# The low-rank product with both weight halves in one stationary tile, and a bias table built by copies

**Profile.** The page is one execution under the profiler, slowest core; times in us unless marked ns, Lnnn a source line. Parts: engine busy times, 40 slices in busy tenths (PEclk is TensorE's granted clock), DMA queues, the critical chain, the costliest instruction groups (busy, mean ns, idle before and its releaser), DMA issues.

```text
span 2241.3 us, 24489 instructions
## 1 busy us (share of the span) xinstructions
PE 2228.0 (99%) x10396; PEld 1850.7 (83%) x10396; DVE 1263.3 (56%) x1028; ACT 991.1 (44%) x951; POOL 216.6 (10%) x225
## 2 busy tenths in 40 slices
PE   9999999999999999999999999999999999999998
PEld 7888888888888888888888888888888888888886
DVE  6487645545556545555544544454555576676655
ACT  6454654333333443344433333333444455555542
POOL 1023000000000000000000100000100122253201
PEclk9999999999999999999999999999999999999999
DMA  9555556677877766655556555555556755555663
GB/s 318 183 171 168 169 181 197 206 215 223 240 233 231 216 201 202 225 184 187 188 191 191 182 197 195 185 192 188 188 188 206 239 189 174 188 170 182 209 233 118
DMA packets 217101, 444.97 MB, mean 199 GB/s; under 512 B 9301, under 2 KB 10469, under 8 KB 216097
## 3 DMA queue, kind: packets, MB, share of 16 engines
q1 hardware_dynamic: 206944, 411.07, 55.6%
q0 software_dynamic: 9760, 32.24, 6.1%
q10 hardware_dynamic: 288, 0.10, 0.0%
HBM read 427.14 MB, written 12.06 MB: 196 GB/s over the span
## 4 chain that ended last, share of the span: by engine, by line
PE 97%; DVE 1%; DMA 1%; issue 1%; ACT 0%; POOL 0%; SPq 0%; POOLq 0%; DVEq 0%; ACTq 0%
PE acc L1331 31%; PE acc L1332 31%; PE acc L1333 31%; PE side L1341 2%; PE side L1419 1%; PE side L1355 1%; PE side L1391 1%; PE side L1405 0%; DMA bia<-rb_scratch 0%; DMA raw<-in_w_in 0%; POOL bia L550 0%; ACT whi L652 0%; POOL bia L547 0%; PE side L1375 0%; PE side L1374 0%
## 5 line engine op out<-in xcount | busy, mean ns | idle before, releaser
L929 DVE TENSOR_TENSOR wlo<-raw,whi 128x2048 fp32r<-128x2048 f32 x380 | 892.3, 2348 | 760.7 <-ACT whi L652 760.5
L652 ACT ACTIVATE whi<-raw 128x2048 fp32r<-128x2048 f32 x380 | 727.7, 1915 | 781.4 <-PE acc L1333 754.0
L1331 PE MATMUL acc<-whi,setA_lo 128*128 128x512 f32 x1792 | 700.6, 391 | 0.8 <-DVE wlo L961 0.8
L1332 PE MATMUL acc<-wlo,setA_hi 128*128 128x512 f32 x1792 | 697.4, 389 | 0.0
L1333 PE MATMUL acc<-whi,setA_hi 128*128 128x512 f32 x1792 | 697.4, 389 | 0.0
L1331 PE MATMUL acc<-whi,setB_lo 128*128 128x512 f32 x1280 | 502.9, 393 | 0.0
L1332 PE MATMUL acc<-wlo,setB_hi 128*128 128x512 f32 x1280 | 498.7, 390 | 0.0
L1333 PE MATMUL acc<-whi,setB_hi 128*128 128x512 f32 x1280 | 498.4, 389 | 0.0
L1331 PEld LDWEIGHTS acc<-whi,setA_lo 128*128 128x128 f32 x1792 | 336.4, 188 | 71.6 <-issue 1.7
L1333 PEld LDWEIGHTS acc<-whi,setA_hi 128*128 128x128 f32 x1792 | 336.3, 188 | 70.0
L1332 PEld LDWEIGHTS acc<-wlo,setA_hi 128*128 128x128 f32 x1792 | 336.5, 188 | 68.6
(11 more groups left out here) (208 smaller groups left out, 1011.5 us busy)
## 6 DMA issues: line engine op xcount, KB each, us to landing
raw<-in_w_in SPq DMA_DIRECT2D x188, 1024.0 KB, 5.2
raw<-in_w_ffn_up SPq DMA_DIRECT2D x64, 1024.0 KB, 5.2
raw<-in_w_ffn_down SPq DMA_DIRECT2D x64, 1024.0 KB, 5.1
raw<-in_w_gla_out SPq DMA_DIRECT2D x16, 1024.0 KB, 5.2
raw<-in_w_conv_out SPq DMA_DIRECT2D x16, 1024.0 KB, 5.1
raw<-in_w_o SPq DMA_DIRECT2D x16, 1024.0 KB, 5.1
raw<-in_w_out SPq DMA_DIRECT2D x16, 1024.0 KB, 5.1
t_scratch<-t5v POOLq DMA_DIRECT2D x8, 512.0 KB, 7.2
```

The source lines that it names most:

```text
L652: e.activation(whi[r][:, :, :], raw[r][:, :, :], ACT.Copy).then_inc(s_hi, 1)
L929: e.tensor_tensor(wlo[r][:, :, :], raw[r][:, :, :], asf(whi[r][:, :, :]), ALU.subtract).then_inc(s_lo, 1)
L1331: e.matmul(o, xl, whi[r][:, k, :], start=kk == 0, stop=False)
L1332: e.matmul(o, xh, wlo[r][:, k, :], start=False, stop=False)
```

**Timings so far.**

| what | value |
|---|---|
| time, median of 3 runs | 2242.17 us (2241.79 to 2242.32) |
| profiled execution, its own time | 2243.3 us |
| its span | 2241.3 us |
| TensorE matmuls, busy | 2228.0 us, 99% of the span, x10396 |
| VectorE, ScalarE, GpSimd busy | 56%, 44%, 10% |
| granted TensorE clock, mean | 0.998 |
| weight loads 128x16 of the low-rank product | 94 ns each |
| weight loads 128x64 of line 1419 | 134 ns each |
| twelve matmuls of line 1419, 256 columns each | 1820.73 us to the next at 1822.10 us |
| GpSimd's idle time ahead of its first `table_out`, at 315.06 us | 20.25 us |

**Computes.**

```python
# first block: the input projection has 16 columns "lr" of low rank, which make the gates
proj = einsum('bsd,dn->bsn', h, w_in)              # h: 256 x 2048
(q, k, v, r, lr, cb, cc, cx, ga, gb) = split(proj)
gate_pre = einsum('bsr,rk->bsk', lr, w_gate_up) + b_gate
...
# second block: the dilated attention adds a bias that depends on the distance alone
bias = take(t5_table, _t5_buckets(rel * dilation)) # t5_table: 32 buckets x 16 heads
s = where(mask, q @ k * scale + bias, NEG_INF)
```

**Change tried.** The high and low halves of the low-rank weights stand in one stationary tile of 48 columns: high in columns 0 to 15, zeros in 16 to 31, low in 32 to 47. Each of the 16 pieces then takes two matmuls for three, with a result of 48 rows. ScalarE copies rows 32 to 47 out of PSUM, and VectorE adds rows 0 to 15. (The product of the low halves is now also in the sum.) The bias table is no longer a product: GpSimd loads the turned bucket table (16 heads by 32 buckets) and copies each bucket's column to the distances that it covers.

```diff
+def buckets():
+    ...
+    first = [0] + [i for i in range(1, 511) if bucket[i] != bucket[i - 1]]
+    return [(int(bucket[i]), i, j - i) for i, j in zip(first, first[1:] + [511])]
...
# GpSimd
+            e.memset(asf(wlr2[:, :, 16:32]), 0.0).then_inc(s_st, 1)
...
                     if job == "tables":
                         e.wait_ge(*full("mix", 3, 1))
-                        e.dma_start(oneh[:, :], C["oneh"]).then_inc(s_tab, 16)
-                        e.dma_start(t5t[:, :], T["t5_bias_2"]).then_inc(s_tab, 16)
+                        e.dma_start(t5c[:, :], T["lay_t5"]).then_inc(s_tab, 16)
...
+                        e.wait_ge(s_tab, 16)
+                        e.memset(t5v[:, 511:512], 0.0).then_inc(s_t5v, 1)
+                        for b, i, n in BUCKETS:
+                            e.tensor_copy(t5v[:, i:i + n],
+                                          t5c[:, b:b + 1].to_broadcast([16, n])).then_inc(s_t5v, 1)
                     elif job == "table_out" and a < 8:
                         e.wait_ge(s_mm, s)
-                        e.wait_ge(*seen("t5"))
+                        e.wait_ge(s_t5v, 1 + len(BUCKETS))
...
# ScalarE
-                    elif job == "t5":
-                        n = SN["t5",]
-                        e.wait_ge(*full("t5"))
-                        e.activation(t5v[:, :], side[n % 4][0:16, :], ACT.Copy).then_inc(s_read[n % 4], 1)
...
                     elif job == "lr":
                         n = SN[job,]
                         e.wait_ge(*full(job))
-                        e.activation(lrT[:, :], side[n % 4][0:16, 0:256], ACT.Copy).then_inc(s_read[n % 4], 1)
+                        e.activation(lrT[:, :], side[n % 4][32:48, 0:256], ACT.Copy).then_inc(s_lr, 1)
...
# VectorE
-                        e.tensor_tensor(wlr_lo[:, :, :], wlr[:, :, :], asf(wlr_hi[:, :, :]), ALU.subtract).then_inc(s_wl, 1)
+                        e.tensor_tensor(wlr2[:, :, 32:48], wlr[:, :, :], asf(wlr2[:, :, 0:16]), ALU.subtract).then_inc(s_wl, 1)
...
+                    elif job == "lr":
+                        n = SN[job,]
+                        e.wait_ge(s_lr, 1)
+                        e.tensor_tensor(lrT[:, :], side[n % 4][0:16, 0:256], lrT[:, :], ALU.add).then_inc(s_read[n % 4], 1)
...
# TensorE
-                    if job == "t5":
-                        bank, done = take(("t5",))
-                        e.wait_ge(s_tab, 32)
-                        e.matmul(bank[0:16, :], t5t[:, :], oneh[:, :], start=True, stop=True).then_inc(done, 1)
-                    elif job == "lr":
+                    if job == "lr":
                         e.wait_ge(s_wl, 1)
                         bank, done = take(("lr",))
-                        o = bank[0:16, 0:256]
+                        e.wait_ge(s_st, 3)
+                        o = bank[0:48, 0:256]
                         for k in range(16):
-                            e.matmul(o, wlr_hi[:, k, :], A_lo[:, k, :], start=k == 0, stop=False)
-                            e.matmul(o, wlr_lo[:, k, :], A_hi[:, k, :], start=False, stop=False)
-                            f = e.matmul(o, wlr_hi[:, k, :], A_hi[:, k, :], start=False, stop=k == 15)
+                            e.matmul(o, wlr2[:, k, :], A_lo[:, k, :], start=k == 0, stop=False)
+                            f = e.matmul(o, wlr2[:, k, :], A_hi[:, k, :], start=False, stop=k == 15)
                         f.then_inc(done, 1)
```

More of the change, by code:

```diff
@@ L40, in jobs @@
         out.append(("tables", 0))
-    if s == 48:
-        out.append(("t5", 0))
     if 50 <= s < 155 and s % 7 == 1:
@@ L117, in side_uses @@
         return [("turn_sc",)]
-    if job in ("t5", "lr", "lr_turn", "lr_back"):
+    if job in ("lr", "lr_turn", "lr_back"):
         return [(job,)]
@@ L145 @@
 TN = {}
+def buckets():
+    rel = np.arange(511) - 255
+    half, exact = 16, 8
+    n = np.abs(rel)
+    large = exact + (np.log(np.maximum(n, 1) / exact) / np.log(1024 / exact) * (half - exact)).astype(np.int64)
+    bucket = (rel > 0) * half + np.where(n < exact, n, np.minimum(large, half - 1))
+    first = [0] + [i for i in range(1, 511) if bucket[i] != bucket[i - 1]]
+    return [(int(bucket[i]), i, j - i) for i, j in zip(first, first[1:] + [511])]
+BUCKETS = buckets()
 def number():
@@ L219, in two_block_program @@
         lrs3 = at("lrs3", "Y", 8 * KB, [80, 256], f32r)
-        oneh = at("oneh", "X", 0, [32, 512])
         t5v = at("t5v", "X", 2 * KB, [16, 512])
         RB = at("RB", "X", 4 * KB, [16, 7, 128])
-        t5t = at("t5t", "X", 8 * KB, [32, 16])
+        t5c = at("t5c", "X", 8 * KB, [16, 32])
         GA = at("GA", "Y", 0, [128, 2, D])
@@ L260, in two_block_program @@
         wlr = at("wlr", "W", 0, [128, 16, 16])
[L261 to L265, removed]
+        wlr2 = at("wlr2", "W", 1 * KB, [128, 16, 48], f32r)
+        ones = at("ones", "W", 4 * KB, [128, 256])
+        lrT = at("lrT", "W", 5 * KB, [16, 256])
+        lrn = at("lrn", "W", 6 * KB, [128, 2, 16])
         ident = small("ident", [128, 128])
@@ L304, in two_block_program @@
         s_id, s_vt, s_c = sem("s_id"), sem("s_vt"), sem("s_c")
-        s_tab, s_rb, s_rbd, s_t5 = sem("s_tab"), sem("s_rb"), sem("s_rbd"), sem("s_t5")
+        s_tab, s_t5v, s_rb, s_rbd, s_t5 = sem("s_tab"), sem("s_t5v"), sem("s_rb"), sem("s_rbd"), sem("s_t5")
         s_x1, s_gf, s_xs, s_mk, s_ln = sem("s_x1"), sem("s_gf"), sem("s_xs"), sem("s_mk"), sem("s_ln")
@@ L323, in two_block_program @@
         s_ms, s_rt, s_rstd = sem("s_ms"), sem("s_rt"), sem("s_rstd")
+        s_lr = sem("s_lr")
         s_st, s_gh, s_gl, s_lh = sem("s_st"), sem("s_gh"), sem("s_gl"), sem("s_lh")
@@ L764, in scalar @@
                         root(a)
-                    elif job == "t5":
-                        n = SN["t5",]
-                        e.wait_ge(*full("t5"))
-                        e.activation(t5v[:, :], side[n % 4][0:16, :], ACT.Copy).then_inc(s_read[n % 4], 1)
                     elif job == "lr_split":
                         e.wait_ge(s_c, 48)
-                        e.activation(wlr_hi[:, :, :], wlr[:, :, :], ACT.Copy).then_inc(s_wh, 1)
-                        e.wait_ge(s_st, 2)
+                        e.activation(wlr2[:, :, 0:16], wlr[:, :, :], ACT.Copy).then_inc(s_wh, 1)
+                        e.wait_ge(s_st, 3)
                         for p in (0, 64):
@@ L1519, in shape_constants @@
     c["lvl"] = lv
[L1521 to L1528, removed]
     tq = np.arange(2)[None, :, None] * 128 + np.arange(128)[:, None, None]
@@ L1542 @@
 _INS = ["x", "w_in", "w_gate_up", "w_gla_out", "conv_w", "w_conv_out", "w_o",
-        "w_ffn_up", "w_ffn_down", "g_final", "w_in_2", "w_out_2", "t5_bias_2", "na_rpb_2", "ln_gain_2", "ln_bias_2"]
+        "w_ffn_up", "w_ffn_down", "g_final", "w_in_2", "w_out_2", "na_rpb_2", "ln_gain_2", "ln_bias_2"]
 def kernel(**inputs):
@@ L1556 @@
     columns = [_np.ascontiguousarray(inputs[name]).reshape(-1, 128).T for name in _VECTORS]
-    for name, a in (("lay_xt", turned), ("lay_vec", _np.concatenate(columns, axis=1))):
+    for name, a in (("lay_xt", turned), ("lay_vec", _np.concatenate(columns, axis=1)),
+                    ("lay_t5", _np.ascontiguousarray(inputs["t5_bias_2"]).reshape(32, 16).T)):
         a = _np.ascontiguousarray(a)
```

**After the run.** The kernel needs nearly the same time, 0.17% less.

The changed kernel takes 2238.43 us (median of 20 runs, 2237.90 to 2239.55) where the kernel before took 2242.11 us beside it (20 runs, 2241.50 to 2243.80). That is 3.68 us or 0.16% less; the ratio is 0.9983 with a 95% interval of 0.9977 to 0.9989, so the gain lies clear of 1.

A forecast was written before the change was run, and what follows sets the result against it. The prediction took TensorE, with 97% of the chain that ended last, to bound the kernel everywhere. Savings of 1.87 and 1.06 us, together 2.93 us, gave 2242.17 - 2.93 = 2239.2 us, range 2238.3 to 2240.9 us.

The forecast's parts named there:

- forecast of no clear change: Whole kernel: time within 0.2% of before, chance 0.91; faster by more 0.05, slower by more 0.04.
- The low-rank term: TensorE's low-rank product, 97.02 to 102.64 us: 32 matmuls remain of 48, saving 16 x 0.117 = 1.87 us; wider tile costs nothing.
- The table term: TensorE around the bias table's product: 1.28 us gap shrinks to an ordinary 0.22 us step, giving back 1.06 us.
- nothing added would reach the end: VectorE's add and evacuation end several microseconds before the transposes at 108.41 us; GpSimd's 32 copies fit 20 idle us.
- the forecast's way to a slower kernel: Copies or VectorE's add delay the weights' split beyond its slack; TensorE waits some 8 us net, 2247.3 us; slower chance 0.04.
- the two savings: On TensorE: 1.87 us from the low-rank product and 1.06 us from the table product, together 2.93 us, nearly one for one.

**Why the prediction was off by a fifth, and its forecast of no clear change missed.**

**The main cause: TensorE issues less.** The kernel after is 3.68 us faster (2238.43 against 2242.11 us), and about 3.04 us of that is the work taken from TensorE, which is busy from the first weights to the last. The low-rank product takes 3.75 us instead of 5.62 us, the table product's place 0.22 us instead of 1.28 us, and the matmul behind it follows 0.11 us sooner. With this work put back as dead work, and all the rest of the change kept, the kernel took 2241.69 us against 2241.91 us for the kernel before, a ratio of 0.9999: the gain was gone. The low-rank half alone gave 1.60 us, the table alone 1.06 us, each with an interval of about 2 us to either side; the traces carry the split between them.

**The low-rank term was right.** The forecast was 16 matmuls at 0.117 us, 1.87 us; the stretch shrank by 1.87 us. It also charged nothing for the wider tile, and the matmuls with 48 columns start every 0.117 us like those with 16. The Trainium skill, "TensorE: Matmul & The Clock Gate", section "Back-to-back issue gap", has the spacing in a stream of weight loads and matmuls set by both; here three times the stationary columns left it as it was. An estimate by that section's formula for an isolated matmul of 256 moving columns is 109 ns; the trace has 117 ns, 8 ns more, and the trace is what the sum went by.

**The table term was mis-sized.** The forecast was 1.06 us, from the gap around the product. It measured 1.17 us, since the first large matmul behind the product was followed by the next after 0.34 us and not 0.23 us. The cost of this product reached one instruction past the gap.

**That nothing added would reach the end was right.** VectorE's add and the evacuation behind it end at 101.94 us, 4.1 us before the transposes at 106.08 us read the result. GpSimd's copies (27, not the 32 that the forecast counted) take 7.92 us in a stretch where it stood idle for 20.25 us. With dead work in TensorE and all additions kept the kernel was no slower than before, so the forecast's way to a slower kernel, that the copies or the add hold up VectorE's split of the weights and cost 8 us, did not occur. (It was put at 2247.3 us; 8 us on the forecast's 2239.2 us are 2247.2 us.)

**The step that failed: that the two savings were the whole sum.** 2.93 us were forecast, 3.04 us of that kind were measured, and the kernel gained 3.68 us, and 3.53 us when it was compared again. The forecast read TensorE's 97% of the chain that ended last as TensorE bounding the kernel everywhere, and so put the rest of its stream down as fixed. It is not. From 2042 to 2087 us, late in the attention, the chain of the profile before runs through late loads of bias and the work behind them, off TensorE. In the kernel before, one profiled execution had TensorE wait 0.84 us for VectorE late in the attention, at 2087 us, behind a bias load that kept GpSimd waiting for 4.75 us; in two profiled executions of the changed kernel GpSimd waited 3.78 and 3.48 us, and TensorE not at all.

With the loads of the last eight heads left out of both kernels, which removes this wait, the two lie 2.94 us apart, as the two products ask. So the 0.5 to 0.6 us beyond them most likely are waits for late loads that the kernel before has more of. This rests on medians and is not shown; the single comparisons are uncertain by about 2 us. Nor do they come from a few high times, as the lowest times of the two kernels lie 3.60 and 3.46 us apart in the two comparisons. Against the kernel before beside each, the dead work took back 3.3 to 3.5 us of 3.5 to 3.7 us, an estimate from the medians; so most of what lies beyond the two products seems to go with TensorE's instructions too, and not with what was added. By which way the change shortens the waits stays open. A candidate is a 16 KB fetch of instructions, which ran amid the late load in the kernel before (GpSimd waited 4.75 us) and 1.3 us after it had landed in the changed one (3.78 us).

**The chances.** "Within 0.2%" had 0.91, and 0.16% does fall within it, with the time inside the range of 2238.3 to 2240.9 us, at its lower edge. But the interval of the ratio, 0.9977 to 0.9989, lies clear of 1. The change made the kernel faster by more than the measurement is uncertain, and a forecast of no clear change was the wrong way to say a gain of 2.9 us in a kernel whose 20 runs span 2.3 us before and 1.65 us after. With the two products alone the time would have been about 2239.1 us, inside the range; the 0.6 us that the sum did not have took it to the edge.

**What to carry to other kernels.**

Where one engine is busy for 99% of the span, as here, work taken from it can come off the end one for one: read its cost from the distance between the starts of its neighbours, and look one instruction further; here that gave the two products to about a tenth of a microsecond, of a gain that was 0.6 us larger. Look also at where the chain leaves that engine, even for 3%: a wait there can shift with the change. Put the saved work back as dead work to test whether it was the cause: here it undid the gain and left all the rest of the change in place. For what is left over, one profile of each kernel cannot tell a wait that comes and goes from an effect of the change; compare the lowest times as well as the medians.

**What the runs showed that was not expected.**

- The end of the program is not free of what came before it: with the bias loads of the last eight heads left out, the span ended 6.42 us behind the last add, in both kernels, where it ended 2.80 us behind it in the changed kernel with the loads. In that time GpSimd's closing `DRAIN` runs, for 7.12 us without the loads and 3.44 us with them, though the last store of the output had landed by 2239.1 us of 2243.2 us in the kernel before without the loads. Why it lasts longer is open.
- The same add of GpSimd takes 1.3 us or 2.8 us, by what VectorE does beside it. In the kernel after VectorE subtracts two SBUF tiles from 2046.30 to 2048.59 us, and GpSimd's add, alone 1.29 to 1.32 us, takes 2.84 us and ends 1.16 us behind the subtraction:

```profile
2046.30 2.29 DVE L942 TENSOR_TENSOR wlo<-raw,whi 128x2048 fp32r<-128x2048 f32 x1 [0.99 <-ACT whi L669]
...
2046.91 2.84 POOL L563 TENSOR_TENSOR bia<-bia,msk 128x512 f32<-128x512 f32 x1 [1.69 <-DMA bia<-rb_scratch]
```

  The Trainium skill, "SBUF — State Buffer", section "Who interferes with whom", states that an instruction of VectorE with two inputs in SBUF contends with a GpSimd instruction that reads SBUF, that the port pair they share is an exclusive lock, and that the order of issue decides who blocks. The trace agrees: 2.84 us is the 1.68 us that were left of the subtraction and 1.16 us, a little less than the add takes alone.
- A product in plain float32 of only 32x16 by 32x512 cost TensorE 1.17 us, as much as five of the 128x128 by 128x512 products in float32r beside it, which start every 0.23 us.
